# Gate and up products of a SwiGLU layer: high and low halves side by side, one wide and one narrow matmul a product

## The chip, the cores and the metric

One Trainium2 chip, one core of it. The metric is the device time of one execution in microseconds. TensorE multiplies, ScalarE and VectorE read its results from PSUM (eight banks of 128 x 512 float32) and prepare its operands in SBUF, GpSimd does small work, SyncE (SP) starts transfers.

## What is computed

One decoder layer on 512 tokens of width 2048, float32 in and out. After attention:

```python
x = x + mix @ w_out
h = rmsnorm(x, ffn_norm)
gate = h @ w_gate          # 2048 -> 5632
up   = h @ w_up
x = x + (silu(gate) * up) @ w_down
out = rmsnorm(x, final_norm)
```

The changed stage computes gate and up.

## The kernel before

**High and low halves.** Float32 operands are split into a high part that TensorE takes exactly in its float32r format, and a low part, the rest. A product of two float32 matrices is then three matmuls into the same accumulator: high x high, high x low, low x high (`three`, lines 441 to 445).

**Seven products.** Gate and up are computed by a seven-product scheme for 2 x 2 blocks: the blocks are gate/up on the one side (with pairs of 128-row slices of the inner dimension) and the two 256-token halves on the other. For a pair of slices, seven sums and differences of the token blocks (`s_raw` to `s_hi`, `s_lo`, 256 columns each) meet seven of the weight blocks (`t_raw` to `t_hi`, `t_lo`, 128 columns each). The token side is prepared once, for all eight pairs, and stays in SBUF. The weight side streams.

**Groups and doubles.** Gate and up have 44 groups of 128 columns (`TILES`). A group is four doubles (`DOUBLES`), and a double handles two pairs of slices: one 256 KB load each of w_gate and w_up, `t_sums` on VectorE (lines 1453 and 1456), `t_high` on ScalarE (line 996), `t_low` on VectorE (line 1462), then on TensorE 2 x 7 products of three matmuls of 256 columns (`double`). There are 176 doubles. `t_raw`, `t_hi` and `t_lo` have three buffers (`RING_T`); double j is loaded when `t_low` of j-3 is done, and `t_high` of j waits until TensorE has used j-3. The first eight doubles belong to groups 0 and 1 in mixed order (`FIRST`), because the last blocks of the token side are prepared while they run.

**Banks and sums.** A group's seven products accumulate in four banks, two 256-column products a bank (`PRODUCTS`), and groups alternate between two sets of four. When a group is complete, ScalarE copies the bank named CROSS (`cross`, lines 1005 and 1006), and VectorE forms gate and up from the other banks and the copy with four instructions of 512 columns (`post_first` and `post_second`, lines 1473 to 1482), two of them some doubles later than the others. SP stores the 512 KB result to HBM (`gu_mid`, line 365). The down projection reads it back by groups (`load_gu`).

**Order of the work.** The order on each engine is written out by hand. The loop bodies `six_groups` interleave, for j from 8 to 31 of each turn, `t_high` on ScalarE, `t_sums(j)` and `t_low(j-1)` on VectorE, and the work on finished groups at j % 4 of 0, 2 and 3. On TensorE all 176 doubles are unrolled. After double 27 the rows' scale r2 is spread over a bank (`spread_r`) and copied to `r2_bc`. The down projection begins with `gate_scaled`, `silu`, `gate_times_up`, `down_high` and `down_low` for its first slices, interleaved with the splits of w_down's blocks (`split`); group 43's sums are formed at its step 6.

Of the kernel before, what the change touches and what calls it, by code (L numbers as in the profile page):

```python
# [8 lines left out]
F32 = mybir.dt.float32  # L9
# [68 lines left out]
BOTH, CROSS, OTHER, SPREAD = 0, 1, 2, 3  # L78
SPREAD_T = 27
# [15 lines left out]
def build(nc, x, x_turned, gain_cols, w_in, sinks, w_out, w_gate, w_up, w_down, final_norm, c_dist, c_lnm, c_band, c_slope, c_ident, x_mid, gu_mid, out):  # L95
# [91 lines left out]
    s_hi = [sb(f"s_hi{j}", [P, QUAD, HALF], F32R, at=places_s[j]) for j in range(KD // 2)]  # L187
    s_lo = [sb(f"s_lo{j}", [P, QUAD, HALF], F32R, at=places_s[j] + S_SIZE) for j in range(KD // 2)]
# [7 lines left out]
    gu_out = [sb(f"gu_out{r}", [P, 4, HALF], at=place_ez + 4096 * r) for r in range(2)]  # L196
    crossed = sb("crossed", [P, 3, HALF], at=place_ez + 8192)
    junk = sb("junk", [P, SEQ], at=place_ez + 9216)
    r2_bc = sb("r2_bc", [P, SEQ], at=place_x)
    r2_wide = sb("r2_wide", [P, NT, P], at=place_x + 6144)  # L200

    places_u = [place_x + 2048, place_raw0, place_raw0 + 4096, place_raw1, place_raw1 + 4096,
# [45 lines left out]
    crossed_done, post_done = sem("crossed_done"), sem("post_done")  # L248
    gu_stored = [sem(f"gu_stored{r}") for r in range(2)]
# [72 lines left out]
    def _(sp):  # L322
# [38 lines left out]
        def store_gu(i, gj):  # L361

            dst = gu_mid[bass.ds(LOOP_G * i + gj, 1), :, :].rearrange("o p c -> p (o c)")
            sp.wait_ge(post_done, 4 * (LOOP_G * i + gj) + 4)
            sp.dma_start(dst, gu_out[gj % 2][:, :, :].rearrange("p a c -> p (a c)")).then_inc(gu_stored[gj % 2], 16)

# [5 lines left out]
        with sp.Fori(0, 7) as i:  # L372
            for j in range(8, 32):
                load_double(i, j)
                if j % 4 == 2:
                    store_gu(i, j // 4 - 2)

        def load_gu(i, k):

            src = gu_mid[bass.ds(8 * i + k, 1), :, :].rearrange("o p c -> p (o c)")  # L380
            if isinstance(i, int) and i < 2:
                sp.wait_ge(gu_stored[k % 2], 16 * (4 * i + k // 2 + 1))
# [8 lines left out]

        load_gu(0, 0)
# [9 lines left out]
        store_gu(7, 0)  # L402
        for s in range(4, 32):
# [9 lines left out]
            if s == 15:  # L413
                store_gu(7, 1)
            if 16 <= s < 24:
                load_gu(1, s - 16)
        for r in range(2):
            sp.wait_ge(gu_stored[r], 16 * TILES // 2)
# [21 lines left out]
    def _(pe):  # L440
# [82 lines left out]
        def double(j):  # L523
# [3 lines left out]
            for q in range(2):  # L527
                sh, sl = s_hi[2 * d + q], s_lo[2 * d + q]
                for ti, si, which, h in PRODUCTS:
                    b = bank[BANK_SET[gj % 2][which]][:, HALF * h:HALF * (h + 1)]  # L530
                    if j == SPREAD_T + 1 and q == 0 and which == SPREAD:
                        pe.wait_ge(rbc_done, 2)
                    mm = three(b, t_hi[r][:, ti, q, :], t_lo[r][:, ti, q, :], sh[:, si, :], sl[:, si, :],
                               d == 0 and q == 0 and h == 0, d == DOUBLES - 1 and q == 1)
            mm.then_inc(t_used, 1)

        def down_unit(i, s):
# [6 lines left out]
            for t in range(NT):  # L544
                if k == 0 and isinstance(i, int) and i == 0 and n < 2:
                    pe.wait_ge(post_done, 4 * (TILES - 1 + n))
                elif k == 0:
                    pe.wait_ge(grp_taken, 4 * group + t - 7)
# [177 lines left out]
        for j in range(ALL_T):  # L726
# [5 lines left out]
            if g >= 2 and d == 0:  # L732
                pe.wait_ge(post_done, 4 * (g - 1))
            double(j)
            if j == 0:
                turn_mix(NC - 1)
            if j == SPREAD_T:
                pe.wait_ge(post_done, 4 * g)
                spread_r(r2_wide, 2, BANK_SET[(g + 1) % 2][SPREAD])
# [28 lines left out]
    def _(act):  # L768
# [194 lines left out]
        def s_high(j):  # L963

            act.wait_ge(s_sum_done, 3 * (j + 1))
            nc.scalar.activation(s_hi[j][:, :, :].rearrange("p a c -> p (a c)"),
                                 s_raws[j == 5][:, 2:9, :].rearrange("p a c -> p (a c)"), ACT.Copy).then_inc(s_hi_done, 1)
# [31 lines left out]
        def cross(i, gj):  # L999

            b = half_banks(gj, CROSS)
            act.wait_ge(t_used, used_by(i, gj))
            if not (isinstance(i, int) and i == 0 and gj == 0):
                act.wait_ge(post_done, 4 * (LOOP_G * i + gj) - 2)
            nc.scalar.activation(crossed[:, 0:2, :], b, ACT.Copy).then_inc(crossed_done, 1)
            nc.scalar.activation(crossed[:, 2, :], b[:, 0, :], ACT.Copy).then_inc(crossed_done, 1)
# [70 lines left out]
        def six_groups(i):  # L1077

            for j in range(8, 32):
                first = isinstance(i, int) and i == 0  # L1080
                if first and j == SPREAD_T + 3:
                    act.wait_ge(rbc_ready, 2)
                    nc.scalar.activation(r2_bc[:, :], half_banks(SPREAD_T // 4 + 1, SPREAD).rearrange("p a c -> p (a c)"),
                                         ACT.Copy).then_inc(rbc_done, 1)
                t_high(i, j)
                if first and j == 8:
                    cross(0, 0)
                if j % 4 == 2:
                    cross(i, j // 4 - 1)
# [22 lines left out]
        def down(i, next_tiles):  # L1112

            first = isinstance(i, int) and i == 0
            for s in range(32):
# [7 lines left out]
                if first and s == 6:  # L1123
                    cross(7, 1)
# [9 lines left out]
        silu(0, 1)  # L1134
        split(U_DOWN // 4, 0)
        down_high(0, 0)
        silu(0, 2)
        split(U_DOWN // 4, 1)
        down_high(0, 1)
        silu(0, 3)  # L1140
        split(U_DOWN // 4, 2)
# [5 lines left out]
        def squares_of(m0, count):  # L1147

            for m in range(m0, m0 + count):
# [3 lines left out]
                nc.scalar.activation(junk[:, :], x_res[:, t, 512 * n:512 * (n + 1)], ACT.Square,  # L1153
# [21 lines left out]
    def _(dve):  # L1175
# [267 lines left out]
        def s_low(j):  # L1443

            dve.wait_ge(s_hi_done, j + 1)
            nc.vector.tensor_tensor(s_lo[j][:, :, :], s_raws[j == 5][:, 2:9, :], s_hi[j][:, :, :].bitcast(F32), ALU.subtract).then_inc(s_lo_done, 1)
# [19 lines left out]
        def post_first(i, gj):  # L1466

            g, z, b = LOOP_G * i + gj, gu_out[gj % 2], half_banks(gj, BOTH)
            dve.wait_ge(t_used, used_by(i, gj))
            dve.wait_ge(crossed_done, 2 * g + 2)  # L1470
# [332 lines left out]
```

## Time and profile before

| | |
|---|---|
| Time, median of 3 runs | 2062.38 us (2062.03 to 2062.65) |
| Profiled execution | 2061.74 us, of which the trace's span is 2059.9 |
| TensorE busy | 2040.1 us (99%) |
| VectorE busy | 1445.6 us (70%) |
| ScalarE busy | 873.9 us (42%) |
| GpSimd busy | 117.9 us (6%) |
| Gate/up on TensorE | 679.9 to 1573.3 us, 7392 matmuls of 128x256 |
| Down projection after it | matmuls of 128x512 |

The profile records one execution. A row of it names the engine, the line of the kernel, the operation, the tile written and the tiles read. TensorE has two tracks, PE for matmuls and PEld for weight loads. Matmul durations overlap, so the pace of a stream is read from starts or from counts in a stretch, not from the duration of one. Instructions of VectorE (DVE) and ScalarE (ACT) overlap by some 0.1 us too.

### The profile page before, as it was taken

Reading aid. Unit: us, or ns where it says so; the run is one execution under the profiler, and the core shown is the slowest. Engines: PE = TensorE matmul, PEld = TensorE weight load, DVE = VectorE, ACT = ScalarE, POOL = GpSimd, SP = SyncE. Lnnn points to the kernel's source line nnn. Section 1 sums busy time; section 2 is a strip of 40 time slices with the busy share of each in tenths; the row PEclk is TensorE's granted clock in tenths of the full one; section 3 lists DMA queues with packets and bytes.
Section 4 is the critical chain, followed back from the end, with each engine's and each line's share of the span. In section 5 each row is a group of like instructions: output and inputs, shape, how many; then the busy total and the mean of one; then the engine's idle time right before and its main releaser. Section 6 shows DMA issues by size and latency. Waiting matters only on the chain.

```text
span 2059.9 us, 34907 instructions
## 1 busy us (share of the span) xinstructions
PE 2040.1 (99%) x12844; PEld 1847.1 (90%) x12844; DVE 1445.6 (70%) x2164; ACT 873.9 (42%) x1365; POOL 117.9 (6%) x191
## 2 busy tenths in 40 slices
PE   9999999999999899999999999999999999999998
PEld 7888888887888899999999999999999888888886
DVE  5666666667766898888887878888887646545446
ACT  5455555555346533333333333333334333333333
POOL 0122222222100000000000000000000000000000
PEclk9999999999999999999999999999999999999999
DMA  8322222224344344444444444444447763654433
GB/s 286 86 78 72 71 74 75 71 75 150 82 113 132 110 143 139 124 133 123 136 129 135 133 123 139 128 133 123 134 130 229 253 179 96 178 144 130 138 96 133
DMA packets 263727, 265.61 MB, mean 129 GB/s; under 512 B 14016, under 2 KB 194496, under 8 KB 262592
## 3 DMA queue, kind: packets, MB, share of 16 engines
q1 hardware_dynamic: 255408, 248.04, 40.5%
q10 hardware_dynamic: 8208, 15.98, 2.1%
q8 instruction: 83, 1.36, 0.3%
q14 instruction: 28, 0.23, 0.0%
HBM read 232.51 MB, written 31.46 MB: 128 GB/s over the span
## 4 chain that ended last, share of the span: by engine, by line
PE 84%; issue 5%; DVE 5%; ACT 4%; DMA 1%; ACTq 0%; DVEq 0%; POOL 0%; SPq 0%; POOLq 0%
PE bank L443 18%; PE bank L445 18%; PE bank L444 18%; PE bank L487 9%; PE bank L488 9%; PE bank L489 9%; ACT w_hi L774 1%; ACT probs L817 1%; PE bank L576 1%; DMA raw<-in_w_in 1%; DVE w_lo L1179 1%; PE bank L593 1%; PE bank L592 1%; ACT qB_both L795 0%; DVE pt_lo L1188 0%
## 5 line engine op out<-in xcount | busy, mean ns | idle before, releaser
L443 PE MATMUL bank<-s_hi,t_hi 128*128 128x256 f32 x2464 | 698.4, 283 | 5.5 <-DVE t_lo L1462 5.5
L444 PE MATMUL bank<-s_lo,t_hi 128*128 128x256 f32 x2464 | 698.0, 283 | 0.0
L445 PE MATMUL bank<-s_hi,t_lo 128*128 128x256 f32 x2464 | 698.0, 283 | 0.0
L996 ACT ACTIVATE t_hi<-t_raw 128x1792 fp32r<-128x1792 f32 x176 | 299.6, 1703 | 536.5 <-PE bank L445 511.3
L1179 DVE TENSOR_TENSOR w_lo<-raw,w_hi 128x512 fp32r<-128x512 f32 x364 | 253.5, 697 | 386.9 <-ACT w_hi L774 384.7
L443 PEld LDWEIGHTS bank<-s_hi,t_hi 128*128 128x128 f32 x2464 | 473.8, 192 | 6.2 <-issue 6.2
L444 PEld LDWEIGHTS bank<-s_lo,t_hi 128*128 128x128 f32 x2464 | 473.8, 192 | 0.0
L445 PEld LDWEIGHTS bank<-s_hi,t_lo 128*128 128x128 f32 x2464 | 473.8, 192 | 0.0
L1462 DVE TENSOR_TENSOR t_lo<-t_raw,t_hi 128x1792 fp32r<-128x1792 f32 x176 | 356.3, 2025 | 147.6 <-ACT t_hi L996 146.9
L774 ACT ACTIVATE w_hi<-raw 128x512 fp32r<-128x512 f32 x364 | 229.1, 630 | 481.8 <-PE bank L489 354.9
L487 PE MATMUL bank<-w_hi,down_hi 128*128 128x512 f32 x640 | 249.0, 389 | 0.0
L488 PE MATMUL bank<-w_lo,down_hi 128*128 128x512 f32 x640 | 249.0, 389 | 0.0
L489 PE MATMUL bank<-w_hi,down_lo 128*128 128x512 f32 x640 | 249.0, 389 | 0.0
L443 PE MATMUL bank<-h_hi,w_hi 128*128 128x512 f32 x544 | 218.1, 401 | 2.0 <-DVE w_lo L1179 1.5
L1453 DVE TENSOR_TENSOR t_raw<-t_raw 128x1024 f32<-128x1024 f32 x176 | 214.3, 1217 | 4.7 <-DMA t_raw<-in_w_up 4.7
L445 PE MATMUL bank<-h_hi,w_lo 128*128 128x512 f32 x544 | 212.9, 391 | 0.0
L444 PE MATMUL bank<-h_lo,w_hi 128*128 128x512 f32 x544 | 212.9, 391 | 0.0
L487 PEld LDWEIGHTS bank<-w_hi,down_hi 128*128 128x128 f32 x640 | 120.2, 188 | 24.9
L489 PEld LDWEIGHTS bank<-w_hi,down_lo 128*128 128x128 f32 x640 | 120.2, 188 | 24.9
L488 PEld LDWEIGHTS bank<-w_lo,down_hi 128*128 128x128 f32 x640 | 120.2, 188 | 24.8
L445 PEld LDWEIGHTS bank<-h_hi,w_lo 128*128 128x128 f32 x544 | 102.1, 188 | 22.4
L443 PEld LDWEIGHTS bank<-h_hi,w_hi 128*128 128x128 f32 x544 | 102.4, 188 | 21.3 <-DVE w_lo L1179 1.7
(154 smaller groups left out, 2266.2 us busy)
## 6 DMA issues: line engine op xcount, KB each, us to landing
raw<-in_w_down SPq DMA_DIRECT2D x176, 256.0 KB, 2.9
t_raw<-in_w_gate SPq DMA_DIRECT2D x174, 256.0 KB, 3.1
t_raw<-in_w_up SPq DMA_DIRECT2D x174, 256.0 KB, 3.4
raw<-in_w_in SPq DMA_DIRECT2D x136, 256.0 KB, 2.6
gu_mid<-gu_out SPq DMA_DIRECT2D x44, 512.0 KB, 3.9
gu_s<-gu_mid SPq DMA_DIRECT2D x44, 512.0 KB, 5.0
raw<-in_w_out SPq DMA_DIRECT2D x64, 256.0 KB, 2.9
x_row<-in_x ACTq DMA_DIRECT2D x4, 1024.0 KB, 13.1
```

The lines of the kernel that those rows point to most:

```text
L443: nc.tensor.matmul(out_ap, st_hi, mv_hi, start=start, stop=False, skip_group_check=True)
L444: nc.tensor.matmul(out_ap, st_hi, mv_lo, start=False, stop=False, skip_group_check=True)
L445: return nc.tensor.matmul(out_ap, st_lo, mv_hi, start=False, stop=stop, skip_group_check=True)
L487: nc.tensor.matmul(b[:, :], ah[:, ts], w_hi[:, slot, :], start=first, stop=False, skip_group_check=True)
L488: nc.tensor.matmul(b[:, :], ah[:, ts], w_lo[:, slot, :], start=False, stop=False, skip_group_check=True)
L489: return nc.tensor.matmul(b[:, :], al[:, ts], w_hi[:, slot, :], start=False, stop=last, skip_group_check=True)
L576: mm = nc.tensor.transpose(bank[BANK_PT][:, c0 + P * n:c0 + P * (n + 1)], probs[h % 2][:, e:e + P], ident[:, :])
L774: nc.scalar.activation(w_hi[:, s, :], raw[:, s, :], ACT.Copy).then_inc(w_hi_done, 1)
L996: nc.scalar.activation(t_hi[r][:, :, :, :].rearrange("p a q c -> p (a q c)"), t_raw[r][:, 1:8, :, :].rearrange("p a q c -> p (a q c)"), AC ...
L1179: nc.vector.tensor_tensor(w_lo[:, s, :], raw[:, s, :], w_hi[:, s, :].bitcast(F32), ALU.subtract).then_inc(w_lo_done, 1)
L1453: nc.vector.tensor_tensor(x[:, 2:6, :].rearrange("p (a b) c -> p a b c", b=2), x[:, 0:9:8, :].unsqueeze(2).broadcast_to([P, 2, 2, HALF]), ...
L1462: nc.vector.tensor_tensor(t_lo[r][:, :, :, :].rearrange("p a q c -> p (a q c)"), t_raw[r][:, 1:8, :, :].rearrange("p a q c -> p (a q c)"), ...
```

## The change

Groups 0 and 1 are computed as before. For groups 2 to 43, the low and high halves of the token side lie next to each other, so that one matmul of 512 columns multiplies `t_hi` with both, and one of 256 columns multiplies `t_lo` with the high half. Each of the seven products has a bank of its own: columns 0 to 255 hold high x high and low x high, columns 256 to 511 high x low. All groups use the same seven banks; the eighth takes r2. For each product ScalarE copies both halves of the bank to SBUF (`take_products`: 14 copies a group), following TensorE product by product. VectorE adds the halves (a fold of 1792 columns) and then forms gate and up in five instructions (`post`), all in `part`, which has one buffer. The order in `post` is at j % 4 of 3, behind `t_sums(j)` and `t_low(j-1)`; the copies stand before `t_high(j)` at j % 4 of 2. GpSimd's queue stores the result. The last group's copies stand in the start of the down projection, its `post` at step 6 as before.

```diff
+SEVEN = [(0, 4, 4), (6, 3, 5), (5, 2, 6), (2, 5, 1), (3, 1, 2), (1, 6, 0), (4, 0, 3)]
+SEVEN_BANK = (0, 4, 6, 1, 2, 3, 5)
+POSTS = 5
+BANK_R2 = 7
...
-    s_hi = [sb(f"s_hi{j}", [P, QUAD, HALF], F32R, at=places_s[j]) for j in range(KD // 2)]
-    s_lo = [sb(f"s_lo{j}", [P, QUAD, HALF], F32R, at=places_s[j] + S_SIZE) for j in range(KD // 2)]
+    s_two = [sb(f"s_two{j}", [P, QUAD, 2, HALF], F32R, at=places_s[j]) for j in range(KD // 2)]
+    s_hi = [s_two[j][:, :, 0, :] for j in range(KD // 2)]
+    s_lo = [s_two[j][:, :, 1, :] for j in range(KD // 2)]
...
+    part = sb("part", [P, QUAD, HALF], at=place_ez)
+    part_low = sb("part_low", [P, QUAD, HALF], at=place_x)
...
+    def taken_by(i, gj):
+        g = LOOP_G * i + gj
+        return 4 * (g + 1) if isinstance(g, int) and g < 2 else 14 * g - 6
...
+        def double_wide(j):
+            r, (g, d) = j % RING_T, (j // DOUBLES, j % DOUBLES)
+            pe.wait_ge(t_lo_done, j + 1)
+            for i, (ti, si, _) in enumerate(SEVEN):
+                b = bank[SEVEN_BANK[i]]
+                if d == 0 and g == 2:
+                    pe.wait_ge(bank_taken, 4 if i < 4 else i + 1)
+                elif d == 0:
+                    pe.wait_ge(bank_taken, taken_by(0, g - 2) + 2 * (i + 1))
+                for q in range(2):
+                    both = s_two[2 * d + q][:, si, :, :].rearrange("p a c -> p (a c)")
+                    nc.tensor.matmul(b[:, :], t_hi[r][:, ti, q, :], both,
+                                     start=d == 0 and q == 0, stop=False, skip_group_check=True)
+                    mm = nc.tensor.matmul(b[:, 0:HALF], t_lo[r][:, ti, q, :], both[:, 0:HALF], start=False,
+                                          stop=d == DOUBLES - 1 and q == 1, skip_group_check=True)
+                if d == DOUBLES - 1 and i < QUAD - 1:
+                    mm.then_inc(prod_ready, 1)
+            mm.then_inc(t_used, 1)
...
-            if g >= 2 and d == 0:
-                pe.wait_ge(post_done, 4 * (g - 1))
-            double(j)
+            if g < 2:
+                double(j)
+            else:
+                double_wide(j)
...
+        def slots_free(i, gj, stored_too):
+            g = LOOP_G * i + gj
+            act.wait_ge(post_done, POSTS * g)
+            if stored_too:
+                act.wait_ge(gu_stored, 16 * g)
+
+        def take_halves(gj):
+            act.wait_ge(t_used, used_by(0, gj))
+            if gj == 0:
+                act.wait_ge(s_sum_done, 3 * 8)
+            else:
+                slots_free(0, gj, True)
+            for which, slots in ((BOTH, slice(0, 4, 3)), (CROSS, slice(4, 6)), (OTHER, slice(1, 3)), (SPREAD, slice(6, 7))):
+                b = half_banks(gj, which)
+                if which == SPREAD:
+                    b = b[:, 0:1, :]
+                nc.scalar.activation(part[:, slots, :], b, ACT.Copy).then_inc(bank_taken, 1)
+
+        def take_products(i, gj, i0=0, i1=QUAD):
+            g = LOOP_G * i + gj
+            for p in range(i0, i1):
+                b, slot = bank[SEVEN_BANK[p]], SEVEN[p][2]
+                if p == 0:
+                    slots_free(i, gj, False)
...
+                        act.wait_ge(folded, g - 2)
+                if p == 3:
+                    slots_free(i, gj, True)
+                if p < QUAD - 1:
+                    act.wait_ge(prod_ready, (QUAD - 1) * (g - 2) + p + 1)
+                else:
+                    act.wait_ge(t_used, used_by(i, gj))
+                nc.scalar.activation(part_low[:, slot, :], b[:, HALF:2 * HALF], ACT.Copy).then_inc(bank_taken, 1)
+                nc.scalar.activation(part[:, slot, :], b[:, 0:HALF], ACT.Copy).then_inc(bank_taken, 1)
...
+                if j % 4 == 2 and not (first and j == 10):
+                    take_products(i, j // 4 - 1)
                 t_high(i, j)
                 if first and j == 8:
-                    cross(0, 0)
-                if j % 4 == 2:
-                    cross(i, j // 4 - 1)
+                    take_halves(0)
+                if first and j == 10:
+                    take_halves(1)
...
         silu(0, 0)
-        silu(0, 1)
         split(U_DOWN // 4, 0)
         down_high(0, 0)
+        split(U_DOWN // 4, 1)
+        split(U_DOWN // 4, 2)
+        take_products(7, 1, 0, 5)
+        silu(0, 1)
+        take_products(7, 1, 5, QUAD)
+        down_high(0, 1)
...
+        def post(i, gj):
+            g = LOOP_G * i + gj
+            dve.wait_ge(bank_taken, taken_by(i, gj))
+            if not (isinstance(g, int) and g < 2):
+                nc.vector.tensor_tensor(part[:, :, :], part[:, :, :], part_low[:, :, :], ALU.add).then_inc(folded, 1)
+                dve.wait_ge(folded, g - 1)
+            nc.vector.tensor_tensor(part[:, 1, :], part[:, 1, :], part[:, 5, :], ALU.add).then_inc(post_done, 1)
+            nc.vector.tensor_tensor(part[:, 2, :], part[:, 2, :], part[:, 4, :], ALU.add).then_inc(post_done, 1)
+            dve.wait_ge(post_done, POSTS * g + 2)
+            nc.vector.tensor_tensor(part[:, 1:3, :], part[:, 1:3, :], part[:, 0:4:3, :], ALU.add).then_inc(post_done, 1)
+            dve.wait_ge(post_done, POSTS * g + 3)
+            nc.vector.tensor_tensor(part[:, 1:3, :], part[:, 1:3, :], part[:, 6:7, :].broadcast_to([P, 2, HALF]), ALU.add).then_inc(post_done, 1)
+            nc.vector.tensor_tensor(part[:, 0:4:3, :], part[:, 0:4:3, :], part[:, 4:6, :], ALU.subtract).then_inc(post_done, 1)
...
                 if first and j == 8:
-                    post_first(0, 0)
-                if j % 4 == 0:
-                    post_second(i, j // 4 - 2)
+                    post(0, 0)
                 if j % 4 == 3:
-                    post_first(i, j // 4 - 1)
+                    post(i, j // 4 - 1)
...
+        def store_gu(g):
+            pool.wait_ge(post_done, POSTS * (g + 1))
+            nc.gpsimd.dma_start(gu_mid[g, :, :], part[:, 0:4, :].rearrange("p a c -> p (a c)")).then_inc(gu_stored, 16)
+
+        for g in range(TILES):
+            store_gu(g)
+            if g == 1:
+                invert(3, slice(0, NT))
```

## Rows read from the trace of the kernel before

**Rows 1.** The page: busy time of each engine, share of the span, instructions.

```profile
PE 2040.1 (99%) x12844; PEld 1847.1 (90%) x12844; DVE 1445.6 (70%) x2164; ACT 873.9 (42%) x1365; POOL 117.9 (6%) x191
```

**Rows 2.** Table of stretches: length, busy per engine (instructions), PEclk, DMA share, GB/s.

```profile
1000.00:1200.00 200.00, 200.00 (x1669) 200.00 (x1668) 163.30 (x160) 74.72 (x60) 0.00 (x0) 1.00 0.43 131
1800.00:2000.00 200.00, 200.00 (x884) 165.65 (x883) 103.63 (x159) 64.06 (x107) 0.00 (x0) 1.00 0.48 128
```

**Rows 3.** Waits from 800 to 1500 us: total us, times, longest.

```profile
ACT t_hi L996 <- PE bank L445: 430.3, 137, 3.4
DVE t_lo L1462 <- ACT t_hi L996: 125.1, 134, 2.9
```

**Rows 4.** Timeline of TensorE at the seam: start, duration, instruction.

```profile
1573.21 0.28 PE L445 MATMUL bank<-s_hi,t_lo 128*128 128x256 f32 x1
1573.33 0.40 PE L487 MATMUL bank<-w_hi,down_hi 128*128 128x512 f32 x1
1573.57 0.40 PE L488 MATMUL bank<-w_lo,down_hi 128*128 128x512 f32 x1
```

**Rows 5.** Timeline of VectorE at the start of gate/up; idle time before, in brackets.

```profile
710.30 1.22 DVE L1453 TENSOR_TENSOR t_raw<-t_raw 128x1024 f32<-128x1024 f32 x1
...
714.60 1.23 DVE L1453 TENSOR_TENSOR t_raw<-t_raw 128x1024 f32<-128x1024 f32 x1 [0.81 <-DMA t_raw<-in_w_up]
...
719.36 0.68 DVE L1474 TENSOR_TENSOR gu_out<-bank,crossed 128x512 f32<-128x512 f32 x1
720.08 0.69 DVE L1480 TENSOR_TENSOR gu_out<-bank,gu_out 128x512 f32<-128x512 f32 x1
720.80 0.69 DVE L1482 TENSOR_TENSOR gu_out<-bank,gu_out 128x512 f32<-128x512 f32 x1
721.41 1.22 DVE L1453 TENSOR_TENSOR t_raw<-t_raw 128x1024 f32<-128x1024 f32 x1
722.54 0.42 DVE L1456 TENSOR_TENSOR t_raw<-t_raw 128x256 f32<-128x256 f32 x1
722.88 2.02 DVE L1462 TENSOR_TENSOR t_lo<-t_raw,t_hi 128x1792 fp32r<-128x1792 f32 x1
724.81 1.22 DVE L1453 TENSOR_TENSOR t_raw<-t_raw 128x1024 f32<-128x1024 f32 x1
...
728.95 1.22 DVE L1453 TENSOR_TENSOR t_raw<-t_raw 128x1024 f32<-128x1024 f32 x1 [0.65 <-DMA t_raw<-in_w_up]
```

**Rows 6.** Timeline of ScalarE: three places of gate/up.

```profile
688.06 1.57 ACT L983 ACTIVATE s_raw<-bank,gains 128x256 f32<-128x256 f32 x4 [0.41 <-PE bank L453]
689.50 0.49 ACT L983 ACTIVATE s_raw<-bank,neg_gain 128x256 f32<-128x256 f32 x1
...
731.02 1.71 ACT L996 ACTIVATE t_hi<-t_raw 128x1792 fp32r<-128x1792 f32 x1 [2.16 <-PE bank L445]
...
1009.12 1.70 ACT L996 ACTIVATE t_hi<-t_raw 128x1792 fp32r<-128x1792 f32 x1 [3.34 <-PE bank L445]
1010.72 0.57 ACT L1005 ACTIVATE crossed<-bank 128x512 f32<-128x512 f32 x1
1011.20 0.38 ACT L1006 ACTIVATE crossed<-bank 128x256 f32<-128x256 f32 x1
```

**Rows 7.** By line: landing of loads (L359) and stores (L365); L1453's waits after 730 us.

```profile
DMA to landing us min/median/max: 2.7/3.2/5.5
DMA to landing us min/median/max: 2.7/3.9/5.8
  DMA t_raw<-in_w_up: 3.9, 6
```

**Rows 8.** Timeline of ScalarE at the start of the down projection.

```profile
1564.24 1.28 ACT L1097 ACT_TABLE_LOAD   x1 [4.06 <-DVE gu_s L1585]
...
1566.59 0.62 ACT L774 ACTIVATE w_hi<-raw 128x512 fp32r<-128x512 f32 x1
1567.11 0.62 ACT L1106 ACTIVATE down_hi<-gu_s 128x512 fp32r<-128x512 f32 x1
```

More of the change, by code:

```diff
@@ L195, in build @@
     t_lo = [sb(f"t_lo{r}", [P, QUAD, 2, P], F32R, at=places_t[r] + S_SIZE) for r in range(RING_T)]
-    gu_out = [sb(f"gu_out{r}", [P, 4, HALF], at=place_ez + 4096 * r) for r in range(2)]
-    crossed = sb("crossed", [P, 3, HALF], at=place_ez + 8192)
+    part = sb("part", [P, QUAD, HALF], at=place_ez)
+    part_low = sb("part_low", [P, QUAD, HALF], at=place_x)
     junk = sb("junk", [P, SEQ], at=place_ez + 9216)
-    r2_bc = sb("r2_bc", [P, SEQ], at=place_x)
-    r2_wide = sb("r2_wide", [P, NT, P], at=place_x + 6144)
-    places_u = [place_x + 2048, place_raw0, place_raw0 + 4096, place_raw1, place_raw1 + 4096,
+    junk_last = sb("junk_last", [P, SEQ], at=place_x)
+    r2_bc = sb("r2_bc", [P, SEQ], at=place_g + 14336)
+    r2_wide = sb("r2_wide", [P, NT, P], at=place_ez + 7168)
+    places_u = [place_ez + 7168, place_raw0, place_raw0 + 4096, place_raw1, place_raw1 + 4096,
                 place_t1, place_t1 + 4096, place_t1 + 8192]
@@ L247, in build @@
     t_sum_done, t_hi_done, t_lo_done, t_used = sem("t_sum_done"), sem("t_hi_done"), sem("t_lo_done"), sem("t_used")
-    crossed_done, post_done = sem("crossed_done"), sem("post_done")
-    gu_stored = [sem(f"gu_stored{r}") for r in range(2)]
+    prod_ready, bank_taken, folded, post_done = sem("prod_ready"), sem("bank_taken"), sem("folded"), sem("post_done")
+    gu_stored = sem("gu_stored")
     gu_loaded = [sem(f"gu_loaded{k}") for k in range(CHUNK)]
@@ L412, in _ @@
                              x_mid[:, 512 * n:512 * (n + 1)].rearrange("(t p) c -> p t c", p=P)).then_inc(x_back[n], 16)
-            if s == 15:
-                store_gu(7, 1)
             if 16 <= s < 24:
                 load_gu(1, s - 16)
-        for r in range(2):
-            sp.wait_ge(gu_stored[r], 16 * TILES // 2)
+        sp.wait_ge(gu_stored, 16 * TILES)
         with sp.Fori(1, CHUNKS - 1) as i:
@@ L544, in down_unit @@
             for t in range(NT):
-                if k == 0 and isinstance(i, int) and i == 0 and n < 2:
-                    pe.wait_ge(post_done, 4 * (TILES - 1 + n))
+                if k == 0 and isinstance(i, int) and i == 0 and n == 0:
+                    pe.wait_ge(bank_taken, taken_by(0, TILES - 2) + 2 * (t + 1))
+                elif k == 0 and isinstance(i, int) and i == 0 and n == 1:
+                    pe.wait_ge(bank_taken, taken_by(0, TILES - 1))
                 elif k == 0:
@@ L965, in s_high @@
             act.wait_ge(s_sum_done, 3 * (j + 1))
-            nc.scalar.activation(s_hi[j][:, :, :].rearrange("p a c -> p (a c)"),
-                                 s_raws[j == 5][:, 2:9, :].rearrange("p a c -> p (a c)"), ACT.Copy).then_inc(s_hi_done, 1)
+            nc.scalar.activation(s_hi[j], s_raws[j == 5][:, 2:9, :], ACT.Copy).then_inc(s_hi_done, 1)
         def s_gained(j):
@@ L1445, in s_low @@
             dve.wait_ge(s_hi_done, j + 1)
-            nc.vector.tensor_tensor(s_lo[j][:, :, :], s_raws[j == 5][:, 2:9, :], s_hi[j][:, :, :].bitcast(F32), ALU.subtract).then_inc(s_lo_done, 1)
+            nc.vector.tensor_tensor(s_lo[j], s_raws[j == 5][:, 2:9, :], s_hi[j].bitcast(F32), ALU.subtract).then_inc(s_lo_done, 1)
         def t_sums(i, j):
@@ L1621, in down @@
                 if first and s == 6:
-                    post_first(7, 1)
-                    post_second(7, 1)
+                    post(7, 1)
                 if s % 8 < 2:
@@ L1635, in down @@
                     down_low(i + 1, s - 25)
-        for k in range(2):
-            gate_scaled(0, k)
+        gate_scaled(0, 0)
         gate_times_up(0, 0)
@@ L1641, in _ @@
         down_low(0, 0)
+        split(U_DOWN // 4, 1)
+        split(U_DOWN // 4, 2)
+        gate_scaled(0, 1)
+        gate_times_up(0, 1)
         gate_scaled(0, 2)
[L1643 to L1644 removed]
+        gate_scaled(0, 3)
         down_low(0, 1)
[L1646 removed]
         gate_times_up(0, 2)
[L1648 removed]
         down(0, CHUNK)
@@ L1749, in _ @@
         invert(2, slice(0, 2 * NT))
-        invert(3, slice(0, NT))
+        def store_gu(g):
[5 more added lines that the diff above has]
+                invert(3, slice(0, NT))
         for t in range(NT):
```

58 lines of the change are left out of this document (10 added, 48 removed).

## The prediction, made before the changed kernel was timed

> **What bounds the kernel now.** I read the page first. TensorE is busy 99% of the span, VectorE, the next, 70% [rows 1]. The table of stretches comes next: in a stretch of gate/up, the changed stage, and in one of the down projection TensorE has no gap at all, at a granted clock of 1.00 (the 2.4 GHz level), but it issues a 256-column matmul every 200/1669 = 0.1198 us and a 512-column one every 200/884 = 0.2262 us [rows 2]. The difference is 0.1064 us for 256 columns, 2.4 columns a ns; what is left, 0.1198 - 0.1064 = 0.0134 us, comes with each matmul whatever its width. The reader should see that a busy TensorE still pays 11% of a narrow matmul for its being a separate one.
>
> Then the waits: ScalarE's t_high waits for TensorE and VectorE's t_low waits for ScalarE [rows 3]. Both engines run ahead as far as three buffers let them and stand still; neither holds TensorE up. From 1000 to 1200 us VectorE is busy 163 of 200 us, ScalarE 75 [rows 2]. So VectorE has 18% to give away, 3.7 us of the 20.1 us of a group (one 128-column slice of gate and up: 4 doubles of 42 matmuls).
>
> **What the change takes from TensorE.** A product of one stationary block was 3 x 0.1198 = 0.3594 us. Now s_hi and s_lo stand side by side, so t_hi goes over both in one 512-column matmul, and t_lo over s_hi in a 256-column one: 0.2262 + 0.1198 = 0.3460 us. The columns are the same; one of three fixed parts goes. Groups 2 to 43 have 42 x 4 doubles x 14 = 2352 such products: 2352 x 0.0134 = 31.5 us. Groups 0 and 1 keep the old form. A group becomes 56 x 0.3460 = 19.38 us instead of 20.13.
>
> The trace has no stream that alternates the widths. Nearest is the seam to the down projection: narrow to wide takes 0.12 us, the first wide 0.24 [rows 4]. If every wide one took 0.24, a product would cost 0.36 and nothing would be saved; the other end is that the fixed part vanished from both matmuls, which no row suggests. I take the steady 0.2262: at the seam each bank's first matmul also has a wait of its own.
>
> The Trainium skill, TensorE: Matmul & The Clock Gate, section Back-to-back issue gap, puts the isolated gap at the columns over 2.4 GHz plus 2.5 ns. By that figure merging would save 2352 x 2.5 ns, an estimate of 5.9 us; the rows at two widths give 13.4 ns, and they decide.
>
> **What it adds to VectorE.** Start to start, VectorE needs 1.13 + 0.34 us for t_sums and 1.93 for t_low, 3.40 a double; 0.61 for 512 columns, 0.34 for 256, and 0.11 more where it waits for its own last result (0.72 against 0.61) [rows 5]. The new post is a fold of 1792 columns, like t_low, 1.93 + 0.11; two 256-column sums, 0.34 and 0.45; then 0.72, 0.61 and 0.61: 4.77 us, where the four instructions of before took about 2.7. A group takes 4 x 3.40 + 4.77 = 18.4 us of VectorE against 19.38 of TensorE. It stays under, but its reserve falls from 3.7 to 1.0 us.
>
> **What it adds to ScalarE.** Fourteen 256-column copies a group for two copies before. Five such copies out of a bank come 0.36 us apart; a 512-column one takes 0.48 [rows 6], so a plain 256-column one is 0.29 to 0.36, and a group 4.1 to 5.0 us. With 4 x 1.6 for t_high ScalarE has 11.5 of 19.4: no bound by itself. But the copies stand ahead of t_high of double a+2 (a: first double of the next group), and VectorE's whole post behind t_low of a+2. With a starting at 0: copies may begin when t_high(a+1) is through, at -2.8; the last product is complete at 0.3, so they end at 1.0 to 2.2; t_high(a+2) to 2.7-3.9; t_low(a+2) to 4.7-5.9; post to 9.5-10.7; t_sums(a+4) to 11.0-12.2; t_low(a+3) to 12.9-14.1. Double a+3 starts at 3 x 4.84 = 14.5. It fits, with 0.4 to 1.6 us to spare. TensorE's new bank waits are satisfied earlier: bank i is free at the latest 2.2 us after the group's start, where bank 6 is wanted at 6 x 0.69 = 4.2.
>
> **The feed.** A load starts when t_low three doubles earlier ends, and its sums can start D = 4.14 to 4.30 us later (724.81 to 728.95, 710.30 to 714.60) [rows 5]. Per group, post, sums and low take 4.77 + 3.40, then one load's latency with sums and low, D + 3.40, then another 3.40: 14.97 + D = 19.2 us. That is 0.2 under TensorE's period. Single late loads (5.5 us at most instead of a median 3.2 [rows 7]) eat the reserve now and then; I charge 1 us in all.
>
> **What is moved.** The store of a group leaves SP's queue for GpSimd's, behind which only small inversions stand, due later. SP's loads lose a 0.4 us issue ahead of them. The slots of part are single now: the copies of the next group's fourth product wait for the store. The ring post, store, copies (8 x 0.3), t_high 1.7, t_low 2.0, post 4.8 closes at about 11.2 us plus the store's latency, so up to 8.2 us of latency hide in 19.4. A store from GpSimd isn't in the trace; the stores from SP took 2.7 to 5.8 us [rows 7]. I take 4 to 6: hidden, and at nothing.
>
> **Head and tail.** In group 0 the four bank copies (three of 0.48 and one) finish 1 us later than the two did, so post and t_low(8) end about 1 us later, at 725.9, and group 2 wants to start near 725.7 (double 8's end releases the t_high at 731.02 [rows 6]; less a double of 5.0 and some 0.3 for the release): about 0.3 us lost. Then group 2's fifth product needs group 1's first bank, copied behind t_high(10) and the first store, at about 729.5 instead of 728.8: 0.8 us; up to 3 more if that store takes 5.8 us and more. At the tail the last group's copies stand between silu 0 and 1. Let TensorE end the stage at F. VectorE's post of group 42 and the last t_low are through at F - 7.7; the scaling of slice 0, ScalarE's table load (1.28 us), silu, splits and down_high at about 0.5 to 0.6 each [rows 8] end at F - 3.0; five products at 0.6 a pair at F; silu 1 at F + 0.55, the last two products at F + 1.75, down_high 1 at 2.3, VectorE's down_low at 3.0. TensorE wants it at 12 x 0.2262 = 2.7, with 0.15 for the release: 0.4 lost. The same count puts slice 2 at 6.4 where 5.8 is wanted: 0.6 more; from then on VectorE needs 2.4 us a slice, TensorE 2.7. The post at step 6 there grows by 2 us, under a lookahead of three units of 2.7 us: nothing. Head and tail: 1.1 + 1.0 us.
>
> **Sum.** -31.5 + 1.1 + 1.0 + 1.0 = -28.4 us. The profiled execution's 2061.7 becomes 2033.3; it lies 0.6 under the median of the runs, so 2034.
>
> **Rivals.** *The feed becomes the bound.* For: 19.2 and 19.38 are close, and D has late cases. Against: after 730 us VectorE waited for a load only 6 times, 3.9 us in all [rows 7]. At D = 4.8 the period is 19.8: 42 x 0.4 = +16, 2050. All but nothing is gained from D = 5.1 on (20.1).
> *The store on GpSimd is late* (the slower side). Above 8.2 us of latency each us costs 42; from 8.9 the gain is gone, and at 10 the time is 2034 + 42 x 1.8 = 2110. For: VectorE would be busy 95% of the time. Against: the slowest store on record is 5.8. The Trainium skill, SBUF - State Buffer, section SBUF: two separate sides, says that a DMA issued by GpSimd starves for its descriptors while VectorE runs a two-port mode, 3.1 instead of 0.62 us in its example. All of this stage's VectorE work has two tensor inputs, and no run here shows whether that counts. An added 2.5 us (its figures, an estimate) would still lie at the edge of 8.2.
> *The merged matmul saves less.* The seam's 0.24 us for the wide one: no gain, and head, tail and copies cost 3: 2065. With half the saving, 2049. Against: the steady rows at both widths.
> *The fixed part shrinks in the narrow one too:* each ns in 2352 products is 2.4 us; below 2029.
>
> **Chances.** Forecast, 2029 to 2038: 0.58. Feed bound, 2038 to 2058: 0.20. Store late or another wait, from 2066 up: 0.09. Less saved: 0.08, spread from 2045 to 2066. More saved: 0.05. A difference of 0.2% (4 us) is about what this kernel's measurement can tell. Faster: 0.58 + 0.20 + 0.05 and a part of the fourth, 0.85; same 0.05; slower 0.10. The range 2029 to 2052 leaves out the last two cases' ends, the store, and the worst of the feed: about 0.2. The forecast's own range is 2029 to 2038.
>
> **What the profile would show.** Right: in the middle of gate/up TensorE still without gaps, 28 matmuls of two widths in 4.84 us; t_high waiting for TensorE but for a shorter time; VectorE at 94 to 96%, 1 us idle a group. The feed rival: TensorE waits for t_low L1462's successor, VectorE's idle time ends on loads. The store rival: a ScalarE copy waits for the store of gu_mid. Less saved: no gaps, but a double longer than 4.9 us. The prediction is wrong if TensorE waits more than about 0.1 us a group.

## The result and the profile after

The changed kernel takes 2050.3 us (median of 4 runs, 2049.9 to 2051.2) against 2062.2 before: a ratio of 0.9945 with a 95% interval of 0.9933 to 0.9956. It is faster by 12 us, inside the range, but less than half of the 28 us that were forecast. The profiled execution took 2050.1, with a span of 2048.3.

The page's busy times first, after [rows 1]:

```profile
PE 2026.3 (99%) x10492; PEld 1721.3 (84%) x10492; DVE 1530.8 (75%) x2250; ACT 1002.2 (49%) x1873; POOL 142.9 (7%) x235
```

2352 matmuls are gone (12844 less 10492), as counted. TensorE is still busy 99%, so what it saved must show in the time of the matmuls that are left. The table of stretches for the stretch of [rows 2]:

```profile
1000.00:1200.00 200.00, 200.00 (x1134) 173.40 (x1133) 187.10 (x184) 105.61 (x180) 5.32 (x10) 1.00 0.43 133
```

The granted clock is 1.00 and TensorE has no gap. Yet 1134 matmuls in 200 us are 567 products, 0.3527 us each; 0.3460 was forecast, and three narrow ones took 0.3594. VectorE is at 93.5%. The timeline of TensorE (start, duration, instruction) shows where it goes:

```profile
1000.12 0.40 PE L547 MATMUL bank<-s_two,t_hi 128*128 128x512 f32 x1
1000.36 0.28 PE L549 MATMUL bank<-s_two,t_lo 128*128 128x256 f32 x1
1000.47 0.40 PE L547 MATMUL bank<-s_two,t_hi 128*128 128x512 f32 x1
1000.71 0.28 PE L549 MATMUL bank<-s_two,t_lo 128*128 128x256 f32 x1
1000.82 0.40 PE L547 MATMUL bank<-s_two,t_hi 128*128 128x512 f32 x1
1001.07 0.28 PE L549 MATMUL bank<-s_two,t_lo 128*128 128x256 f32 x1
```

From start to start a wide matmul takes 0.24 to 0.25 us until the narrow one comes, and that one 0.11 to 0.12 (the two decimals round; the exact starts are read out below). The narrow one costs no more than it did; the wide one costs not its steady 0.2262 but about the 0.24 of the seam in [rows 4].

The waits from 800 to 1500 us, after [rows 3]:

```profile
ACT t_hi L1016 <- PE bank L549: 174.9, 68, 2.8
ACT t_hi L1016 <- DVE t_raw L1509: 148.5, 38, 6.2
DVE t_raw L1506 <- DMA t_raw<-in_w_up: 27.4, 40, 1.7
DVE t_lo L1515 <- ACT t_hi L1016: 17.4, 25, 5.0
```

VectorE's slack is nearly used up: it waits 27.4 us for loads where it waited 3.9 from 730 us on [rows 7], and ScalarE waits for VectorE's sums about as long as for TensorE. In none of these lines TensorE is the one that waits. Over the whole run it waits twice for the new copies, the first time inside this stretch, at 828 us:

```profile
PE bank L547 <- ACT part L1058: 1.3, 1, 1.3
...
PE bank L547 <- ACT part L1037: 0.6, 1, 0.6
```

The new work on VectorE and ScalarE, by their timelines:

```profile
1011.63 2.02 DVE L1524 TENSOR_TENSOR part<-part,part_low 128x1792 f32<-128x1792 f32 x1
1013.68 0.42 DVE L1526 TENSOR_TENSOR part<-part 128x256 f32<-128x256 f32 x1
...
1016.42 1.22 DVE L1506 TENSOR_TENSOR t_raw<-t_raw 128x1024 f32<-128x1024 f32 x1
```

```profile
1004.12 0.36 ACT L1057 ACTIVATE part_low<-bank 128x256 f32<-128x256 f32 x1
1004.38 0.38 ACT L1058 ACTIVATE part<-bank 128x256 f32<-128x256 f32 x1
...
1007.93 1.73 ACT L1016 ACTIVATE t_hi<-t_raw 128x1792 fp32r<-128x1792 f32 x1
```

The post takes 16.42 - 11.63 = 4.79 us (4.77 forecast). Fourteen copies take 3.8 us, 0.27 each (0.29 to 0.36 forecast). The stores, from the page's DMA issues and from the view of their line:

```profile
gu_mid<-part POOLq DMA_DIRECT2D x44, 512.0 KB, 2.9
```

```profile
DMA to landing us min/median/max: 2.9/2.9/5.0
```

### The profile page after: what moved, and what is told of

Read it like the earlier page. It is cut to its first block, busy times and chain, and to the rows that moved or that the text cites. A ratio compares the mean times of both kernels' runs of the same rounds, so it can differ in the third digit from the quotient of the medians.

```text
span 2048.3 us, 30884 instructions
## 1 busy us (share of the span) xinstructions
PE 2026.3 (99%) x10492; PEld 1721.3 (84%) x10492; DVE 1530.8 (75%) x2250; ACT 1002.2 (49%) x1873; POOL 142.9 (7%) x235
## 4 chain that ended last, share of the span: by engine, by line
PE 79%; DVE 7%; ACT 6%; issue 6%; DMA 1%; ACTq 0%; DVEq 0%; POOL 0%; SPq 0%; POOLq 0%
PE bank L547 26%; PE bank L549 13%; PE bank L487 9%; PE bank L489 9%; PE bank L488 9%; PE bank L443 4%; PE bank L445 3%; PE bank L444 3%; ACT w_hi L795 1%; DVE w_lo L1232 1%; ACT probs L838 1%; PE bank L596 1%; DMA raw<-in_w_in 1%; DVE s_two L1499 1%; ACT s_raw L1003 1%
## 5 line engine op out<-in xcount | busy, mean ns | idle before, releaser
L547 PE MATMUL bank<-s_two,t_hi 128*128 128x512 f32 x2352 | 831.5, 399 | 2.0 <-ACT part L1058 1.3
L549 PE MATMUL bank<-s_two,t_lo 128*128 128x256 f32 x2352 | 660.6, 281 | 0.0
L547 PEld LDWEIGHTS bank<-s_two,t_hi 128*128 128x128 f32 x2352 | 441.9, 188 | 112.9 <-issue 1.5
L549 PEld LDWEIGHTS bank<-s_two,t_lo 128*128 128x128 f32 x2352 | 444.3, 189 | 0.0
L1058 ACT ACTIVATE part<-bank 128x256 f32<-128x256 f32 x294 | 126.4, 430 | 0.0
L1057 ACT ACTIVATE part_low<-bank 128x256 f32<-128x256 f32 x294 | 123.5, 420 | 0.0
L445 PEld LDWEIGHTS bank<-h_hi,w_lo 128*128 128x128 f32 x544 | 102.1, 188 | 22.5
```

The lines of the kernel that those rows point to most:

```text
L445: return nc.tensor.matmul(out_ap, st_lo, mv_hi, start=False, stop=stop, skip_group_check=True)
L547: nc.tensor.matmul(b[:, :], t_hi[r][:, ti, q, :], both, start=d == 0 and q == 0, stop=False, skip_group_check=True)
L549: mm = nc.tensor.matmul(b[:, 0:HALF], t_lo[r][:, ti, q, :], both[:, 0:HALF], start=False, stop=d == DOUBLES - 1 and q == 1, skip_group_che ...
```

## The experiments

The account to be tested: the 12 us are what merging saves at the pair's measured time, less what everything else of the change costs. And the open question is why a wide matmul costs more here. **A**: it is the mix of widths, each change between them. **B**: it is that neighbouring matmuls add to the same bank, or the layout of s_two. **C**: it is the narrow matmul that is too short for the next stationary block to be loaded behind it.

In the cuts of code, wide(i, q) and narrow(i, q, n) stand for the two matmul calls of product i and half q of the contraction, n being the columns of the narrow one; "..." marks what is left out.

One table sums up the pairs (W: the wide matmul, N: the narrow one): 400 us over the number of matmuls from 1000 to 1400 us, times two. "Beyond columns" takes off the columns at the 2.4 a ns of [rows 2]; two matmuls that run among their like leave 2 x 13.4 = 26.8 ns, and what a pair takes beyond that is called its surcharge. The counts take in the matmuls that the two ends cut; by the exact starts a pair is 0.3 to 0.6 ns longer.

```
kernel                                pair us   beyond columns   time us
changed: W N W N                       0.3530       33 ns         2050.3
e3  W N W N, neighbours other banks    0.3504       30            2044.0
e8  every other product N N W W        0.3490       29            2042.4
e1  W W N N                            0.3480       28            2039.2
e2  14 W, then 14 N                    0.3472       27            2040.0
e5  W and 320 columns                  0.3797       33            2112.4
e10 W and 448 columns                  0.4374       37            2246.3
e6  W W                                0.4527       26            2284.7
```

The rows of the table of stretches behind it (from 1000 to 1400 us), here of the changed kernel, e1, e2, e3 and e6 in this order:

```profile
1000.00:1400.00 400.00, 400.00 (x2266) 346.76 (x2265) 373.70 (x365) 213.08 (x362) 10.63 (x20) 1.00 0.43 133
```

```profile
1000.00:1400.00 400.00, 400.00 (x2299) 349.02 (x2298) 380.47 (x368) 219.25 (x377) 10.66 (x20) 1.00 0.44 136
```

```profile
1000.00:1400.00 400.00, 400.00 (x2304) 352.52 (x2303) 380.44 (x371) 218.60 (x377) 10.66 (x20) 1.00 0.44 136
```

```profile
1000.00:1400.00 400.00, 400.00 (x2283) 348.45 (x2282) 376.92 (x367) 221.72 (x376) 10.63 (x20) 1.00 0.44 135
```

```profile
1000.00:1400.00 400.00, 400.00 (x1767) 331.23 (x1765) 292.81 (x285) 174.11 (x287) 8.51 (x16) 1.00 0.34 103
```

Next to it, one read-out of the trace's exact starts from 1100 us on: each entry is a width (W 512 columns, N the narrow one) and the ns until the next matmul starts.

```
changed N118 W241 N120 W236 N113 W232 N118 W241 N120 W236 N113 W232
e1      W231 N113 N119 W234 W235 N116 N113 W232 W231 N113 N120 W233
e2      ... N120 N120 N120 W234 W235 W229 W232 W231 W227 W226 W227
e3      N114 W232 N118 W240 N120 W236 N114 W232 N118 W240 N120 W236  two doubles of three
e3      N118 W230 N113 W232 N118 W231 N112 W233 N117 W231 N113 W232  one double of three
e4      N120 N120 N120 N120 N120 N120 N120 N120 N120 N120 N120 N120
e5      N147 W233 N147 W233 N147 W233 N147 W233 N147 W233 N147 W233
e6      W227 W227 W226 W227 W227 W226 W227 W227 W226 W227 W227 W226
e8      N119 N120 N120 W234 W236 W228 W232 N118 N119 N118 N116 W235
e10     N203 W236 N200 W234 N208 W232 N204 W236 N200 W233 N208 W233
```

**e4: the change without its merging.** The new layout, banks, copies, post and store, but each product as three 256-column matmuls:

```diff
-                    nc.tensor.matmul(b[:, :], t_hi[r][:, ti, q, :], both, ...)
...
+                    nc.tensor.matmul(b[:, 0:HALF], hi, x[:, 0:HALF], ...)
+                    nc.tensor.matmul(b[:, HALF:2 * HALF], hi, x[:, HALF:2 * HALF], ...)
+                    mm = narrow(i, q)
```

> Everything of the change (seven banks, copies, fold, store from GpSimd) with three 256-column matmuls a product, as before the change: high x high and low x high into columns 0 to 255, high x low into 256 to 511. All theories: TensorE's pace of before, 0.1198 us a matmul, and the time of before plus head and tail, 2063 to 2065. More than 2066 would mean that copies, fold or bank order cost something by themselves.

Measured: 2064.75 us (10 runs), ratio 1.0014 [1.0004, 1.0023]. The row of the stretch:

```profile
1000.00:1400.00 400.00, 400.00 (x3336) 400.00 (x3335) 367.08 (x357) 211.11 (x359) 10.63 (x20) 1.00 0.43 131
```

400/3336 = 0.1199 us for each matmul, as in [rows 2]. Here six matmuls in a row go into one bank from the new layout, and none of it costs TensorE anything: against B. Everything else of the change costs 2064.75 - 2062.1 = 2.7 us, and merging alone gives 2064.75 - 2050.3 = 14.5 us. By the counts it should give 42 x 4 doubles x 14 products x (3 x 0.1199 - 0.3530) = 15.8. The account closes to 1.3 us; the ten runs of e4 lie 1.6 apart.

**e1: wide, wide, narrow, narrow.** The two halves of a product's contraction are ordered by width:

```diff
             for i in range(QUAD):
...
-                for q in range(2):
-                    wide(i, q)
-                    mm = narrow(i, q)
+                wide(i, 0)
+                wide(i, 1)
+                narrow(i, 0)
+                mm = narrow(i, 1)
```

> Order inside a product: wide, wide, narrow, narrow instead of wide, narrow, wide, narrow. In the changed kernel a wide and a narrow matmul together take 0.3527 us, 0.0067 more than 0.2262 + 0.1198. Theory A (each change of width costs): half the changes, 0.3494 a product, 2352 x 0.0033 = 8 us less, about 2042. Theory B (successive matmuls into the same columns of one bank cost): the four still follow each other in one bank, 2050. Theory C (the next weights don't fit under a narrow matmul that stands ahead of a wide one): one such place in two is left, about 2042, as A.

Measured: 2039.19 us, ratio 0.9889 [0.9872, 0.9905]. The same matmuls, half the changes of width, and 11.1 us less, some 3 more than A and C expected. B's 2050 is out.

**e2: all fourteen wide ones of a double, then the narrow ones** (in the last double of a group in pairs, as in e1):

```diff
+                for i in range(QUAD):
...
+                    wide(i, 0)
+                    wide(i, 1)
+                for i in range(QUAD):
+                    narrow(i, 0)
+                    mm = narrow(i, 1)
```

> In the first three doubles of a group all 14 wide matmuls, then all 14 narrow ones; in the last double as in the run with pairs. Theories A and C: 0.346 us a product in three doubles, 0.3494 in the last, 1764 x 0.0067 + 588 x 0.0033 = 14 us less than the changed kernel, about 2036.5; a group then lasts 19.4 us, and if VectorE and the loads (14.97 + 4.2 to 4.4) become the bound, 2036 to 2040 with TensorE waiting for t_low. Theory B: two and two in one bank are left, between 2040 and 2050.

Measured: 2039.96 us, ratio 0.9891 [0.9874, 0.9907]. In TensorE's pace it is the best of the orders (2304 matmuls, e1 2299), not in the whole: its TensorE waits 1.0 us longer than e1's for the copy ahead of group 2's fifth product (1.6 and 0.6) and 0.5 longer at the start of the down projection. In the read-out the narrow ones stay at 120, and about five wide ones after them are 1 to 9 ns too long before they settle at 227.

**e3: widths alternate, but neighbours in different banks.** The narrow matmul of a product comes after the wide one of the next:

```diff
+            for k in range(len(items) + 2):
+                if k < len(items):
...
+                    wide(*items[k])
+                if k >= 2:
+                    mm = narrow(*items[k - 2])
...
```

> Widths alternate as in the changed kernel, but the narrow matmul of a product follows the wide one of the next product: no two neighbours share a bank, apart from none at the ends of a double. Theories A and C: the pace stays at 0.352 to 0.353 us a pair, 2049 to 2051. Theory B: 0.346, 2035.

Measured: 2044.04 us, ratio 0.9911 [0.9895, 0.9928]. Only the first two and the last two matmuls of a double share a bank with a neighbour. Two doubles of three still have, but for their ends, the read-out of the changed kernel to within a ns (114, 232, 118, 240, 120, 236) and take 4.926 and 4.933 us, where those of the changed kernel take 4.94 to 4.95. The third alternates its widths just as strictly and takes 4.868, hardly more than 14 x 0.3467 = 4.853, the time without a surcharge. B doesn't explain the first, and A, a cost that comes with each change of width, doesn't explain the second. What makes one double of three differ no run shows.

**e5: the narrow matmul with 320 columns** (it adds a part of low times low to the sums):

```diff
-                    mm = narrow(i, q, 256)
+                    mm = narrow(i, q, 320)
```

> Order of the changed kernel, but the narrow matmul takes 320 columns: t_lo times the high half and 64 columns of the low half (low x low is added there). Theory A (a change of width costs by itself): 0.2267 + 0.1467 + 0.0067 = 0.380 us a product, 2050 + 2352 x 0.0267 = 2113. Theory C (behind 256 columns there is too little time for the next weights): the excess goes, 0.3733, 2097.

Measured: 2112.44 us, ratio 1.0245 [1.0224, 1.0265]. A longer narrow matmul leaves the pair at 33 ns beyond columns, so the surcharge stays: against C, as A expected. In the read-out the narrow one takes its own 0.1198 + 64/2400 = 0.1465 and the wide one 233 each time.

**e6: both matmuls with 512 columns** (all of low times low is added):

```diff
-                    mm = narrow(i, q, 256)
+                    mm = narrow(i, q, 512)
```

> Both matmuls of a product take 512 columns: t_lo too goes over high and low half (low x low is added). No change of width is left. Theories A and C: 0.2267 us each as in the down projection, 0.4533 a product, 2050 + 2352 x 0.100 = 2285. If it is the side-by-side layout, or four matmuls in one bank, that slows the wide one (0.236 in the changed kernel), 0.466 to 0.472 and 2315 to 2330.

Measured: 2284.7 us, ratio 1.108 [1.1058, 1.1103]. 400/1767 = 0.2264 us each, with the same operands, layout and banks, and again four matmuls in a row into one bank. With one width the surcharge is gone, so neither the layout nor the shared bank makes it.

**e8: every other product starts with its narrow matmuls**, so that like follows like across products:

```diff
+                if i % 2 == 0 or d == 0:
+                    ...
+                else:
+                    narrow(i, 0)
+                    narrow(i, 1)
+                    wide(i, 0)
+                    mm = wide(i, 1)
```

> The run with pairs, but every other product, outside a group's first double, begins with its narrow matmuls: wide, wide, narrow, narrow, narrow, narrow, wide, wide. The changes of width fall from 14 to 8 a double in 126 doubles. If each return to wide costs the 3.3 ns that the run with pairs shows over 2 x (0.2267 + 0.12), 126 x 3 x 0.0033 = 1.3 us less, 2038; if longer runs make each return dearer, no change.

Measured: 2042.38 us, ratio 0.9907 [0.989, 0.9923]. Fewer changes of width than e1, and slower than e1 (0.3490 us a pair for 0.3480). A price per change, the simple form of A, falls with this too: after four narrow ones nearly all of the next four wide ones are longer than 227 ns (234, 236, 228, 232).

**e10: the narrow matmul with 448 columns** (low times low in part):

```diff
-                    mm = narrow(i, q, 256)
+                    mm = narrow(i, q, 448)
```

> The changed kernel with t_low over 448 columns instead of 256 (it adds parts of low x low to the products, so the sums are other ones). From the steady rows a 448-column matmul is 0.1198 + 192/2400 = 0.1998 us. If any alternation of two widths costs its 6.7 ns per product, a pair is 0.2267 + 0.1998 + 0.0067 = 0.4332 us and 1000 to 1400 us hold 1847 matmuls. If the cost shrinks with the difference between the widths (64 columns instead of 256 or 192), a pair is near 0.4265 us, 1876 matmuls. The whole time is then about 2050.3 + 2352 x 0.080 = 2238, or 2223.

Measured: 2246.26 us (one run). 2 x 400/1829 is a pair of 0.4374, neither forecast: the surcharge is 37 - 27 = 10 ns instead of 6.7. In the read-out both are longer than among their like, the narrow one 200 to 209 (200 by the rows), the wide one 232 to 236. At these widths the surcharge doesn't fade as they come closer; it is gone where they are equal (e6).

**e7: a longer post.** e1 with two more 512-column instructions in VectorE's post of each group, which change no value. It tests the feed's ring of the prediction, 14.97 + D:

```diff
+                nc.vector.tensor_tensor(part_low[:, 0:2, :], part_low[:, 0:2, :], part_low[:, 0:2, :], ALU.max)...
+                dve.wait_ge(extra_done, 2 * (g - 2) + 1)
+                nc.vector.tensor_tensor(part_low[:, 0:2, :], part_low[:, 0:2, :], part_low[:, 0:2, :], ALU.max)...
+                dve.wait_ge(extra_done, 2 * (g - 2) + 2)
                 nc.vector.tensor_tensor(part[:, :, :], part[:, :, :], part_low[:, :, :], ALU.add)...
```

> The run with pairs (2039) and in each group's post two more VectorE instructions of 512 columns that leave the values as they are, each waited for: 2 x 0.72 us. By the ring of the prediction (post, one load's latency, three doubles' work: 14.97 + 4.2 + 1.44 = 20.6 us a group against 19.5) VectorE becomes the bound: 42 x 1.1 = 46 us more, 2085, VectorE waiting for loads and TensorE for t_low. If only VectorE's work counts (18.4 + 1.44 = 19.8): 14 us more, 2053. If there is more room than I think: 2039.

Measured: 2097.82 us, ratio 1.0176 [1.0159, 1.0193]. The waits from 1000 to 1400 us, and VectorE's timeline where the post ends at 1012.69 and the ring's load lands:

```profile
PEld bank L551 <- DVE t_lo L1531: 22.6, 18, 3.0
PE bank L551 <- DVE t_lo L1531: 19.0, 18, 2.8
DVE t_raw L1522 <- DMA t_raw<-in_w_up: 18.2, 22, 1.8
```

```profile
1012.69 1.22 DVE L1522 TENSOR_TENSOR t_raw<-t_raw 128x1024 f32<-128x1024 f32 x1
...
1016.10 1.22 DVE L1522 TENSOR_TENSOR t_raw<-t_raw 128x1024 f32<-128x1024 f32 x1
...
1020.28 1.22 DVE L1522 TENSOR_TENSOR t_raw<-t_raw 128x1024 f32<-128x1024 f32 x1 [0.69 <-DMA t_raw<-in_w_up]
```

TensorE, which waited nowhere in e1's middle, now waits once a group (18 times in 400 us) behind t_low, and VectorE's own idle time ends on the load: the rival "the feed becomes the bound", made to happen by about 1.4 us of work. From t_low's end at 1016.10 to the sums of the load that it released at 1020.28 are 4.18 us, the D of the prediction. Typical groups run at 20.6 us, the ring's figure. The time lies 13 above its 2085: in single groups VectorE waits longer for a load, or for a second one, and these take 21 to 22.5 us. Behind three of TensorE's waits (2.8, 2.1 and 2.6 us) its granted clock also falls, to 0.68, 0.57 and 0.66 on average over the next 4 to 5 us, which can add a little. Of the 1.44 us added, 20.6 - 19.5 = 1.1 come out as a longer group. So VectorE's reserve in e1 was about 0.3 us a group, what the ring leaves (19.5 - 19.2), and not the 5% idle time, 1 us a group, that the busy share suggests.

**e9: the r2 copy behind the bank copies.** e1, with ScalarE's copy of the spread r2 after the fourteen copies of its double instead of ahead of them:

```diff
+                if j % 4 == 2 and not (first and j == 10):
+                    take_products(i, j // 4 - 1)
                 if first and j == SPREAD_T + 3:
                     act.wait_ge(rbc_ready, 2)
                     nc.scalar.activation(r2_bc[:, :], bank[BANK_R2][:, :], ACT.Copy).then_inc(rbc_done, 1)
-                if j % 4 == 2 and not (first and j == 10):
-                    take_products(i, j // 4 - 1)
```

> The order wide, wide, narrow, narrow, and besides ScalarE's copy of the spread r2 stands behind the copies of its double (take_products) instead of ahead of them. If the 1.3 us for which TensorE waited near 828 us came from the r2 copy waiting for TensorE's spread with the bank copies queued behind it, the wait goes and the time is 1 to 1.5 us under that of the order wide, wide, narrow, narrow alone (2039.2), so 2037.7 to 2038.2. If the copies were late for another reason, the wait stays and the time is 2039.

Measured: 2036.7 us (2036.3 to 2037.0), ratio 0.9876 [0.986, 0.9893], the fastest version here. In the changed kernel ScalarE's timeline shows that copy waiting 4.07 us for TensorE's spread, with the bank copies behind it; TensorE's wait of 1.33 us for the second copy follows. (In the kernel before, the same copy waited 4.17 us, and TensorE waited for nothing behind it.)

```profile
827.49 0.60 ACT L1135 ACTIVATE r_bc<-bank 128x512 f32<-128x512 f32 x1 [4.07 <-PE bank L460]
827.98 0.38 ACT L1057 ACTIVATE part_low<-bank 128x256 f32<-128x256 f32 x1
828.25 0.39 ACT L1058 ACTIVATE part<-bank 128x256 f32<-128x256 f32 x1
```

In e9 the r2 copy starts with hardly a wait, and TensorE's wait is gone:

```profile
825.39 0.60 ACT L1152 ACTIVATE r_bc<-bank 128x512 f32<-128x512 f32 x1 [0.15 <-PE bank L460]
```

The gain over e1 is 2.5 us where 1.0 to 1.5 were expected. The starts in the two traces show where it lies. In the double at 820 us e9 saves 1.57 us, and 0.48 more in two doubles near 840, where e1's TensorE waits again, for t_low: 2.05 us for this edit. Another 0.9 lies ahead of group 2, where the two kernels do the same work, and 0.5 goes back in later doubles. The two were not timed side by side, so neither of these is put down to the edit.

## Why the prediction was right in direction and wrong in size

- **The failed term** is the first of the sum: 2352 x 0.0134 = 31.5 us, with the steady 0.2262 for the wide matmul in a stream that alternates. It measured 14.5 us (e4 against the changed kernel): a pair takes 0.3530 us and not 0.3460. By the read-out the wide one takes 0.236 on average and the narrow one 0.117. The prediction had the warning row, the seam's 0.24 [rows 4], and put it down to the bank's own wait there. The stream has no such wait, and shows 0.232 to 0.241. The rival "the merged matmul saves less" is what happened, at its "half the saving, 2049", and with its sign: no gaps, and a double of 4.94 to 4.95 us, longer than 4.9. By the time alone 2050 would fit the feed rival's D = 4.8 as well; what rules that out is that TensorE doesn't wait. 8 in 100 was too little for a price that the trace of before shows only at one width at a time. Why the mixed stream is dearer stays open.
- **VectorE's post** was right: 4.79 us for 4.77, 93.5% busy for 94 to 96. So was **ScalarE** (copies somewhat cheaper). The order of copies, t_high, t_low and post fitted: TensorE waits for none of it from 1000 to 1400 us.
- **The feed** was right in its ring (e7), and its rival did not come, though one of the reasons is that a group takes 19.8 us and not 19.38. The 1 us charged for late loads wasn't used up: one wait of 0.3 us for t_low shows, behind the r2 copy. At e1's 19.5 us the ring's 19.2 still fits.
- **The store on GpSimd** lands in 2.9 us (median; 5.0 at most), sooner than SP's 3.9, and no copy waited for it. The rival is refuted. (The terms of its ring add to 10.9 us, not 11.2; the store had that much more room.) What the Trainium skill's SBUF — State Buffer, section SBUF: two separate sides, says of GpSimd's descriptors starving behind VectorE's two-port modes doesn't show here: VectorE is busy 93.5%, all with two tensor inputs. Whether such instructions ever take one of these modes no run shows.
- **Head and tail**: 2.1 us were charged, and the whole rest of the change costs 2.7 (e4). That the two are near is in part luck. Group 2 starts 0.8 us later than before (726.5), but so does the whole stage in this trace (680.75 instead of 679.96), so the 0.3 forecast doesn't show. From start to start, group 2's fifth product loses 0.8 us (0.8 forecast; 0.6 of it shows as a wait) and the down projection 0.4 (1.0 forecast). The 1.5 at the r2 copy, 1.3 of it shown as a wait, were not foreseen: a one-off instruction ahead of the copies in ScalarE's order, in none of the prediction's counts. The three add to 2.7.
- **The Trainium skill's isolated gap** of 2.5 ns a matmul beyond its columns (TensorE: Matmul & The Clock Gate, Back-to-back issue gap) would, by the prediction's estimate, have made the saving 5.9 us. The runs gave 14.5 in the mix and, by the pace of e2's order, 2352 x (3 x 0.1199 - 0.3472) = 29.4: the 13.4 ns of the rows stand in these streams, the 2.5 are not seen.

## What to carry to other kernels

A price read from a stream of one width holds in such a stream. Where an edit mixes shapes, look for the one seam in the trace at which they meet and take its number for at least one end of the range, with a real chance. Then try the order of like beside like before giving up the gain: the same instructions in another order were worth 11 us here, nearly as much as the whole change. When one engine's order takes on more work, go through the one-off instructions of that order too, since a wait ahead of new work becomes the new work's wait.

## What was not expected of the hardware

- A 512-column matmul takes 0.2267 us among its like (e6) and 0.232 to 0.241 when 256-column ones alternate with it in the changed kernel, at a granted clock of 1.00. The narrow one takes 0.113 to 0.120, and 0.120 among its like (e4). After a run of fourteen narrow ones it takes about five wide ones to come back to 0.227.
- The surcharge of an alternating pair is 6 ns with 256 and with 320 columns, and 10 with 448 (6.7 and 11 by the exact starts). Layout and the accumulating bank are not its cause (e4, e6, most of e3), nor is a narrow matmul too short for the next weights (e5). It doesn't go by the number of changes of width alone (e8), and e3 has doubles with it and doubles nearly without it, both strictly alternating. What in the engine makes it stays open.
- In the changed kernel the starts repeat every three pairs to within a ns from 1000 to 1400 us; in e5 they repeat every pair. e4 has the same DMA share there (0.43) and nearly the same work on VectorE and ScalarE, and all its matmuls start 0.119 or 0.120 us apart. That speaks for a fixed pattern of TensorE's own and against contention with DMAs or other engines; no run tried it directly.
